# Router logits in a layer kernel: split weights stationary, split tokens moving, and a turn back

### Which function is being tuned?

```python
x = x + memory_cross_attention(rmsnorm(x, g_xattn), rmsnorm(mem, g_mem), w_q, w_k, w_v, w_o)
xt = rmsnorm(x, g_ffn).reshape(T, D)
grp_prob = softmax(xt @ w_grp + b_grp)                 # 4 groups
grp_p, grp_idx = top_k(grp_prob, 1)
exp_logits = (xt @ w_rt + b_rt).reshape(T, 4, 8)       # 32 experts
in_grp = take_along_axis(exp_logits, grp_idx[:, :, None], axis=1)[:, 0]
top_logit, top_local = top_k(in_grp, 2)
gates = softmax(top_logit) * grp_p
```

### Which lines change?

The router's weights are split once into a high and a low fp32r part, side by side in 72 columns, and the turned tokens into `h3T_hi` (ScalarE) and `h3T_lo` (VectorE). The logits come from 16 fp32r matmuls a tile with the weights stationary and 128 tokens moving, as 72 rows by 128 tokens. VectorE copies them to SBUF, and one fp32 matmul with a matrix of two stacked identities turns them back and adds the two parts, into the second bank of `scored`. `keep_logits` follows `pT_lo` in VectorE's order; `route_back` ends TensorE's step.

```diff
@@ -969,22 +969,28 @@
         pT_hi, pT_lo = sb("pT_hi", [P, KD, P], F32R), sb("pT_lo", [P, KD, P], F32R)
         prob = sb("prob", [P, XHEADS * MEM])
         h3_sb = sb("h3_sb", [P, D])
-        h3T = sb("h3T", [P, KD, P])
-        wr = sb("w_router", [P, KD, GROUPS + EXPERTS])
+        W = GROUPS + EXPERTS
+        h3T_hi, h3T_lo = sb("h3T_hi", [P, KD, P], F32R), sb("h3T_lo", [P, KD, P], F32R)
+        wr = sb("w_router", [P, KD, W])
+        wr_split = sb("w_router_split", [P, KD, 2 * W], F32R)
+        both_parts = sb("both_parts", [2 * W, W])
+        lT = sb("logits_turned", [2 * W, P])
         ss1, rs1, ss3, r3, half = [sb(n, [P, 1]) for n in ("ss1", "rs1", "ss3", "r3", "att_half")]
         top, shift, total, inv = [sb(n, [P, XHEADS]) for n in ("top", "shift", "total", "inv")]
 
-        wr_in, wr_ready, half_set = sem("wr_in"), sem("wr_ready"), sem("att_half_set")
+        wr_in, wr_scaled, wr_hi, wr_ready, half_set = [sem(n) for n in (
+            "wr_in", "wr_scaled", "wr_hi", "wr_ready", "att_half_set")]
+        zeroed, parts_set = sem("parts_zeroed"), sem("parts_set")
         xa_in, xb_in, x2_out, h3_out = [sem(n) for n in ("xa_in", "xb_in", "x2_out", "h3_out")]
         sq1, ms1, ms1b, r1_done, sq3, ms3, r3_done = [sem(n) for n in (
             "sq1", "ms1", "ms1b", "r1_done", "sq3", "ms3", "r3_done")]
         t1_ps, xT_h, xT_l, s_ps, max_done, shift_done, exp_done, inv_done, prob_done = [sem(n) for n in (
             "t1_ps", "xT_h", "xT_l", "att_s_ps", "max_done", "shift_done", "exp_done", "inv_done", "prob_done")]
-        p_ps, pT_h, pT_l, o_ps, x2_done, h3_done, t3_ps, h3T_done, l_ps, logit_done = [sem(n) for n in (
-            "p_ps", "pT_h", "pT_l", "att_o_ps", "x2_done", "h3_done", "t3_ps", "h3T_done", "l_ps", "logit_done")]
+        p_ps, pT_h, pT_l, o_ps, x2_done, h3_done, t3_ps, h3T_h, h3T_l, lT_ps, lT_done, l_ps, logit_done = [sem(n) for n in (
+            "p_ps", "pT_h", "pT_l", "att_o_ps", "x2_done", "h3_done", "t3_ps", "h3T_h", "h3T_l", "lT_ps", "lT_done",
+            "l_ps", "logit_done")]
         passed, sp_passed = sem("att_pool_passed"), sem("att_sp_passed")
         block = ctx.enter_context(nc.Block())
-        W = GROUPS + EXPERTS
 
 
 
@@ -1059,6 +1065,12 @@
             pool.sem_inc(ms1, 1)
             pool.sem_inc(ms3, 1)
             root1(0)
+            pool.memset(both_parts[:], 0.0).then_inc(zeroed, 1)
+            pool.wait_ge(zeroed, 1)
+            for part in range(2):
+                pool.affine_select(out=both_parts[:], in_=both_parts[:], compare_op=ALU.not_equal, fill=1.0,
+                                   base=-part * W, pattern=[[-1, W]], channel_multiplier=1).then_inc(parts_set, 1)
+                pool.wait_ge(parts_set, part + 1)
             steps(pool, step)
 
         @block.scalar
@@ -1093,7 +1105,7 @@
                     turn1(i + 1)
                 if has(i, -2):
                     act.wait_ge(t3_ps, snap(act, i - 1))
-                    act.activation(h3T[:], by_k(prob_ps), ACT.Copy).then_inc(h3T_done, 1)
+                    act.activation(h3T_hi[:], by_k(prob_ps), ACT.Copy).then_inc(h3T_h, 1)
                 if has(i, -1):
                     act.wait_ge(x2_done, snap(act, i * 1))
                     act.wait_ge(ms3, snap(act, i * 1))
@@ -1106,12 +1118,13 @@
             act.sem_inc(sq1, 1)
             act.sem_inc(sq3, 1)
             act.sem_inc(exp_done, 1)
-            act.sem_inc(h3T_done, 2)
             square1(0)
             turn1(0)
+            act.wait_ge(wr_scaled, 1)
+            act.activation(wr_split[:, :, 0:W], wr[:], ACT.Copy).then_inc(wr_hi, 1)
             steps(act, step)
             act.wait_ge(t3_ps, TILES)
-            act.activation(h3T[:], by_k(prob_ps), ACT.Copy).then_inc(h3T_done, 1)
+            act.activation(h3T_hi[:], by_k(prob_ps), ACT.Copy).then_inc(h3T_h, 1)
 
         @block.vector
         def _(dve):
@@ -1119,9 +1132,17 @@
                 dve.wait_ge(xT_h, snap(dve, j + 1))
                 dve.tensor_tensor(xT_lo[:], by_k(turned), f32(xT_hi[:]), ALU.subtract).then_inc(xT_l, 1)
 
+            def turn3(j):
+                dve.wait_ge(h3T_h, snap(dve, j + 1))
+                dve.tensor_tensor(h3T_lo[:], by_k(prob_ps), f32(h3T_hi[:]), ALU.subtract).then_inc(h3T_l, 1)
+
+            def keep_turned(j):
+                dve.wait_ge(lT_ps, snap(dve, j + 1))
+                dve.tensor_copy(lT[:], scored[0:2 * W, 0:P]).then_inc(lT_done, 1)
+
             def keep_logits(j):
                 dve.wait_ge(l_ps, snap(dve, j + 1))
-                dve.tensor_copy(keep.logits[:, bass.ds(j, 1), :], scored[:, 0:W].unsqueeze(1)).then_inc(logit_done, 1)
+                dve.tensor_copy(keep.logits[:, bass.ds(j, 1), :], scored[:, 512:512 + W].unsqueeze(1)).then_inc(logit_done, 1)
 
             def step(i):
                 n1, n2 = snap(dve, i + 1), snap(dve, i + 2)
@@ -1140,15 +1161,19 @@
                     heads = prob[:].rearrange("p (h m) -> p h m", m=MEM)
                     dve.tensor_tensor(heads, heads, inv[:].unsqueeze(2).broadcast_to((P, XHEADS, MEM)),
                                       ALU.mult).then_inc(prob_done, 1)
+                if has(i, -2):
+                    turn3(i - 2)
                 if has(i, -1):
                     dve.wait_ge(o_ps, snap(dve, i * 1))
                     dve.wait_ge(xb_in, snap(dve, i * 16))
                     dve.tensor_tensor(xb[:], mixed, xb[:], ALU.add).then_inc(x2_done, 1)
                 if has(i, -2):
-                    keep_logits(i - 2)
+                    keep_turned(i - 2)
                 if has(i, 0):
                     dve.wait_ge(pT_h, n1)
                     dve.tensor_tensor(pT_lo[:], by_k(prob_ps), f32(pT_hi[:]), ALU.subtract).then_inc(pT_l, 1)
+                if has(i, -2):
+                    keep_logits(i - 2)
                 if has(i, -1):
                     dve.wait_ge(r3_done, snap(dve, i * 1))
                     dve.wait_ge(x2_done, snap(dve, i * 1))
@@ -1163,11 +1188,16 @@
             dve.sem_inc(pT_l, 1)
             dve.sem_inc(h3_done, 1)
             dve.sem_inc(logit_done, 3)
+            dve.sem_inc(h3T_l, 2)
             turn1(0)
             dve.wait_ge(wr_in, 32)
             gain = keep.cols[:, COLS["g_ffn"]:COLS["g_ffn"] + KD]
-            dve.tensor_tensor(wr[:], wr[:], gain.unsqueeze(2).broadcast_to((P, KD, W)), ALU.mult).then_inc(wr_ready, 1)
+            dve.tensor_tensor(wr[:], wr[:], gain.unsqueeze(2).broadcast_to((P, KD, W)), ALU.mult).then_inc(wr_scaled, 1)
+            dve.wait_ge(wr_hi, 1)
+            dve.tensor_tensor(wr_split[:, :, W:], wr[:], f32(wr_split[:, :, 0:W]), ALU.subtract).then_inc(wr_ready, 1)
             steps(dve, step)
+            turn3(TILES - 1)
+            keep_turned(TILES - 1)
             keep_logits(TILES - 1)
 
         @block.tensor
@@ -1197,11 +1227,17 @@
 
             def route(j):
                 pe.wait_ge(wr_ready, 1)
-                pe.wait_ge(h3T_done, snap(pe, j + 3))
+                pe.wait_ge(h3T_l, snap(pe, j + 3))
                 pe.wait_ge(exp_done, snap(pe, j + 4) if has(j, 2) else TILES + 1)
                 for k in range(KD):
-                    mm = pe.matmul(scored[:, 0:W], h3T[:, k], wr[:, k], start=(k == 0), stop=(k == KD - 1))
-                mm.then_inc(l_ps, 1)
+                    pe.matmul(scored[0:2 * W, 0:P], wr_split[:, k], h3T_hi[:, k], start=(k == 0), stop=False)
+                    mm = pe.matmul(scored[0:2 * W, 0:P], wr_split[:, k], h3T_lo[:, k], start=False, stop=(k == KD - 1))
+                mm.then_inc(lT_ps, 1)
+
+            def route_back(j):
+                pe.wait_ge(parts_set, 2)
+                pe.wait_ge(lT_done, snap(pe, j + 1))
+                pe.matmul(scored[:, 512:512 + W], lT[:], both_parts[:], start=True, stop=True).then_inc(l_ps, 1)
 
             def step(i):
                 if has(i, 0):
@@ -1223,8 +1259,10 @@
                 if has(i, 0):
                     pe.wait_ge(prob_done, snap(pe, i + 1))
                     pe.wait_ge(pT_l, snap(pe, i + 1))
-                    pe.wait_ge(h3T_done, snap(pe, i + 1))
+                    pe.wait_ge(h3T_l, snap(pe, i + 1))
                     turn(prob_ps, prob, p_ps)
+                if has(i, -2):
+                    route_back(i - 2)
 
             pe.sem_inc(p_ps, 1)
             turn1(0)
@@ -1232,6 +1270,7 @@
             pe.wait_ge(logit_done, TILES + 2)
             turn3(TILES - 1)
             route(TILES - 1)
+            route_back(TILES - 1)
 
 
 class Routed:
```

### What does the profiler show before the change?

The page is one execution under the profiler, slowest core; times in us unless marked ns, Lnnn a source line. Parts: engine busy times, 40 slices in busy tenths (PEclk is TensorE's granted clock), DMA queues, the critical chain, the costliest instruction groups (busy, mean ns, idle before and its releaser), DMA issues. The chain is left out here.

```text
span 2360.9 us, 33848 instructions
## 1 busy us (share of the span) xinstructions
PE 2046.6 (87%) x9898; PEld 1692.5 (72%) x9900; DVE 1201.8 (51%) x1333; ACT 972.6 (41%) x1201; POOL 338.5 (14%) x467
## 2 busy tenths in 40 slices
PE   6999999999969889999993598999999899898800
PEld 5788888888859778888882477777777777777600
DVE  3644444435325422322226477687656666756446
ACT  3422322312214422223223266676656666656411
POOL 1321111112200000000003101101010101101055
PEclk9999999999989899999996699999999999999955
DMA  4523423223234311221122488799777878977278
GB/s 130 170 72 125 122 84 126 81 99 107 63 118 167 110 54 71 80 98 71 71 79 99 164 296 301 277 357 334 255 270 253 308 270 273 338 240 260 72 284 302
DMA packets 243349, 416.15 MB, mean 176 GB/s; under 512 B 21280, under 2 KB 100688, under 8 KB 243280
## 3 DMA queue, kind: packets, MB, share of 16 engines
q1 hardware_dynamic: 225280, 349.70, 43.6%
q0 software_dynamic: 18000, 65.54, 7.2%
HBM read 356.97 MB, written 58.20 MB: 176 GB/s over the span
## 5 line engine op out<-in xcount | busy, mean ns | idle before, releaser
L1948 DVE SCALAR_TENSOR_TENSOR moe_w_lo<-moe_raw,gain_cols,moe_w_hi 128x1024 fp32r<-128x1024 f32 x264 | 330.5, 1281 | 33.3 <-ACT moe_w_hi L1875 21.5
L1875 ACT ACTIVATE moe_w_hi<-moe_raw,gain_cols 128x1024 fp32r<-128x1024 f32 x264 | 298.3, 1153 | 43.1 <-PE moe_ps L103 42.8
L101 PE MATMUL moe_ps<-moe_w_hi,moe_xT_hi_A 128*128 128x512 f32 x528 | 213.1, 404 | 3.2 <-DVE moe_xT_lo_B L1969 2.5
L363 ACT ACTIVATE w_hi<-w_raw 128x1024 fp32r<-128x1024 f32 x80 | 84.7, 1060 | 312.0 <-PE mix_ps L103 228.4
L103 PE MATMUL moe_ps<-moe_w_hi,moe_xT_lo_A 128*128 128x512 f32 x528 | 210.2, 398 | 0.0
L102 PE MATMUL moe_ps<-moe_w_lo,moe_xT_hi_A 128*128 128x512 f32 x528 | 210.0, 398 | 0.0
L101 PE MATMUL mix_ps<-hT_hi,w_hi 128*128 128x512 f32 x512 | 200.6, 392 | 1.4 <-issue 1.4
L102 PE MATMUL mix_ps<-hT_lo,w_hi 128*128 128x512 f32 x512 | 199.3, 389 | 0.0
L103 PE MATMUL mix_ps<-hT_hi,w_lo 128*128 128x512 f32 x512 | 199.2, 389 | 0.0
L462 DVE TENSOR_TENSOR w_lo<-w_raw,w_hi 128x1024 fp32r<-128x1024 f32 x80 | 99.2, 1243 | 185.2 <-ACT w_hi L363 185.2
L1951 DVE TENSOR_TENSOR moe_w_lo<-moe_raw,moe_w_hi 128x1024 fp32r<-128x1024 f32 x132 | 157.5, 1222 | 62.1 <-ACT moe_w_hi L1875 61.8
(11 more groups left out here) (332 smaller groups left out, 4469.3 us busy)
## 6 DMA issues: line engine op xcount, KB each, us to landing
moe_raw<-in_w_gate_dram SPq DMA_DIRECT2D x264, 256.0 KB, 4.7
moe_raw<-in_w_up_dram SPq DMA_DIRECT2D x264, 256.0 KB, 5.4
moe_raw<-in_w_down_dram SPq DMA_DIRECT2D x264, 256.0 KB, 4.7
w_raw<-in_w_in_dram SPq DMA_DIRECT2D x80, 512.0 KB, 3.8
y_rows<-y_sb_A POOLq DMA_DIRECT2D x34, 512.0 KB, 7.1
xin<-in_x_dram SPq DMA_DIRECT2D x16, 512.0 KB, 4.4
xres<-in_x_dram SPq DMA_DIRECT2D x16, 512.0 KB, 3.4
x<-xres SPq DMA_DIRECT2D x16, 512.0 KB, 2.7
```

Source lines behind the costliest of these rows:

```text
L101: pe.matmul(out, ahi, bhi, start=first, stop=False)
L363: act.activation(out, w_raw[:, u % 2], ACT.Copy).then_inc(hi_done, 1)
L1875: act.activation(w_hi[:, u], raw[:, b], ACT.Copy, scale=gain(u) if u < GU else 1.0).then_inc(hi_done, 1)
L1948: dve.scalar_tensor_tensor(w_lo[:, u], raw[:, b], gain(u), f32(w_hi[:, u]), ALU.mult, ALU.subtract).then_inc(lo_done, 1)
```

### How fast was the old version?

| | |
|---|---|
| time, median of 3 | 2369.48 us |
| span of the profiled execution | 2360.9 us |
| PE busy | 2046.6 us (87%) |
| DVE busy | 1201.8 us (51%) |
| ACT busy | 972.6 us (41%) |
| attention steps with scores and router both, 894.7 to 1209.0 us | PE busy 314.30 of 314.30 us, DVE 87.47, ACT 89.42, granted clock 1.00 |
| router matmuls (L1203) | x256, 282 ns mean, 31.6 us busy |

### What was expected?

TensorE, busy in every microsecond of the attention stage, was taken to set its end. 2369.5 us plus 38 for waits, 14 for lower clock and 2 for the last tile gave 2423 us, range 2402 to 2447.

### Did it help?

Run time went up by 2.1%.

| | before | after |
|---|---|---|
| time, median | 2370.69 us (2367.22 to 2374.71, 4 runs) | 2418.24 us (2412.28 to 2424.62, 4 runs) |
| span of the profiled execution | 2360.9 us | 2418.6 us |
| one attention step, turn of tokens to turn of tokens | 26.20 us, all of them | 30.36 us on average in 10 of 12, 28.76 us in 2 |

The ratio of after to before is 1.0206, 95% interval 1.0177 to 1.0234: 47.5 us slower. The two profiled executions differ by 57.7 us. From the first scores (822.4 us before, 820.8 after) to the first instruction of the routing stage (1263.46 and 1316.45) they differ by 441.1 against 495.7 us, so 54.6 us of it lie in the attention stage. A step is counted from one turn of tokens on TensorE to the next; 12 whole steps of this kind hold a router tile and a scores product.

The account below looks back on a forecast made before the run.

Parts of the forecast that it names:

- The new wait and its length: Attention stage: next tile's scores wait for the logits copy behind `pT_lo`, 2.9 us of new TensorE idle time in 13 steps.
- The delay was taken as the idle time: Scores start near 1028.5 rather than 1025.59; these 2.9 us were counted as idle time in 13 steps, 38 us.
- The clock behind the wait: After each wait in attention, granted clock 0.53 for 3.6 us loses about 1.6 us; 14 to 21 us, 14 taken.
- The router's own gain: Router matmuls in attention: new cost open, at most the old 1.70 us a tile; any saving lost to the order.
- the feared 0.23 us a matmul: Slow side: each new router matmul takes as long as a 512-column one, router 3.7 us, 13 x 2 us more, 2449 us.
- the rival of a copy in time and a halved router: Attention steps: timely copy, halved router matmuls save 0.85 us in 13 steps, 2358 us; chance of faster 0.03.
- The end of the stage: Last attention tile: a subtraction (1.22 us), two copies and the turn back in series add about 2 us.
- What was taken as unchanged: Start and other stages: splitting the weights is hidden and the other stages don't change; no time added.

### Why the prediction held, and where its sizes were off

The prediction was 2423 us, 2402 to 2447, and 2418.2 us was measured. The main cause of the slowdown is a wait: in 13 steps the scores of the next tile must wait until the logits have left the PSUM area that both use, and the change puts the copy that frees it behind `pT_lo` in VectorE's order. TensorE then stands still for 2.88 us a step, and after most of these waits its granted clock is about half for a while. With the copy put back ahead of `pT_lo` and all else of the change kept, the kernel took 2372.8 us against 2370.4 before, not told apart from it (1.0024, interval 0.9998 to 1.0049). With only this order put into the kernel before, it took 2428.4 us. So the order alone is worth 45 us with the split router and 58 us without it.

- **The new wait and its length.** Forecast: 2.9 us of idle TensorE in each of 13 steps, because the copy hangs on the chain from the output product through residual sum, square, `pT_hi` and `pT_lo`. The trace after has 13 waits of 2.88 us, all released by the copy of the logits, 37.4 us in all. The Trainium skill, page "TensorE: Matmul & The Clock Gate", section "Architectural detail: the array is 16× 32×32, not 1× 128×128", calls the queues of ScalarE and VectorE strictly first in, first out. The trace agrees: in one such step the logits were ready at 1045.18 and copied at 1047.72, although VectorE was free until 1046.58.
- **The delay was taken as the idle time.** Forecast: the scores start 2.9 us late in each step, 38 us in all. This term was a little too large. From the start of the router, which follows the output product, to the next scores it was 2.53 us before (1023.06 to 1025.59) and 5.12 us after (1042.94 to 1048.06), 2.59 us more: ScalarE begins `pT_hi` 0.2 us sooner in the step (2.61 us behind the start of the router instead of 2.81), as the shorter router ends the probabilities' turn sooner. That the idle time came out at 2.88 us, as forecast, is partly luck: the forecast worked out the delay of the scores with the router's length as it was. The idle time is the delay of 2.59, plus 0.67 us that the shorter router leaves empty, less 0.38 us that the turn of the probabilities and the turn back fill beyond what the turn took before (1.21 against 0.83). A step without a fall of the clock takes 28.76 - 26.20 = 2.56 us more, 33.3 us in 13 steps.
- **The clock behind the wait.** Forecast: an idle time of this length brings the granted clock to about half for some 3.6 us, 1.6 us lost each time; for most of 13 steps that gave 14 to 21 us, and 14 was taken, which is about 9 steps. It happened after 11 of the 13 waits, with the granted clock at 0.51 to 0.59 over 3.4 us; a step with it takes 30.36 us and one without 28.76, so 1.60 us each and 17.6 us in all. With the wait filled by spare matmuls no step lost its clock, and the kernel took 2403.9 us instead of 2418.2. The size of one was right, the number of them too small; why 2 of the 13 waits cost no clock, no run shows. The Trainium skill, page "TensorE: Matmul & The Clock Gate", section "HAM oscillation — how this bites in real kernels", describes a kernel in which the clock falls at every wait between bursts of matmuls, and takes half of the time spent at the low level as the price. An estimate by that rule is 3.4 / 2 = 1.7 us a stretch, near the 1.60 us of the steps; in this kernel the clock fell at 11 of 13 waits and not at each.
- **The router's own gain.** Forecast: at most the old 1.70 us, and a saving that the wait swallows. It fell to 1.03 us, 0.065 us from start to start of its matmuls, and the feared 0.23 us a matmul did not come. Even where no long wait stands behind it, little or none of the saving is kept. With the logits written to another PSUM area, so that no scores wait for the late copy, a step takes 26.10 us against 26.20, since the turn back and its start take most of the 0.67 us, and the time was 2370.1 us (1.0017, interval 0.9993 to 1.0041). With the copy put back ahead of `pT_lo` a step takes 26.38 us. So the rival of a copy in time and a halved router, which was to save 0.85 us a step and give 2358 us, had its size wrong too: 2372.8 us were measured.
- **The end of the stage.** Forecast: 2 us for the last tile's subtraction, copies and turn back. From the last matmul of the last turn of tokens to the first instruction of routing it is 68.9 us before and 74.7 after; 4.2 us of the 5.8 are the last of the 13 waits with its lower clock, 1.6 us the tail.
- **What was taken as unchanged.** Forecast: splitting the weights is hidden, and the other stages stay as they are. The first scores start no later (820.8 us against 822.4), and outside the attention stage the two profiled executions differ by 3.1 us.

The terms as measured are 33.3 + 17.6 + 1.6 = 52.5 us, where 38 + 14 + 2 = 54 us were forecast, and the time rose by 47.5 us to 2418.2 us, for 2423 forecast. That the sum came this close is partly luck, as the two errors have opposite signs. In the profiled executions the attention stage is 54.6 us longer: these 52.5 us, and 2.2 us ahead of the first step with a router tile, in a stretch that took 56.9 to 59.2 us in the traces of all the kernels run here (57.0 before, 59.2 after) and so belongs to no term. The 5 us by which the terms exceed the 47.5 us are within what runs of one kernel spread (2356 to 2380 us for the kernel before), and no trace here assigns them.

### What carries over to other kernels?

When an operation is moved in one engine's order, look up who waits for it, and not only what it waits for: the copy took 0.18 us and its place in the order cost 45 us in the changed kernel (2418.2 against 2372.8) and 58 us in the one before (2428.4 against 2370.4). A buffer that two parts of a step share turns a late reader into a stall of the writer; if the order must stay, another area that is written later takes the stall away (2370.1 us here). Price a new gap of TensorE by its length and by the clock of what follows it. The price in clock of one gap can be read from one such gap in the trace of the kernel before (1.6 us here), but not how many of the new gaps will pay it (11 of 13 here).

### What did the runs show of the hardware that was not expected?

- Waits of equal length did not all cost the same: of 13 gaps of 2.88 us, each behind the same work, two (ahead of 988.90 and of 1139.08 us) left the granted clock at 1.00 and 11 did not. With the copy moved in the kernel before, the gaps were shorter, 2.57 us, and 12 of 13 brought the clock down. So in these traces the length alone does not tell; what decides is open. With the copy of the logits put back ahead of `pT_lo`, a gap of 0.50 us in each step left the clock at 1.00 throughout.
- fp32r matmuls with 72 stationary and 128 moving columns started 0.065 us apart, against 0.23 us with 128 stationary and 512 moving columns.
